# Sums of squares of q and k as two rounded passes instead of one f32 pass

**Trace summary.** The page is one execution under the profiler, slowest core; times in us unless marked ns, Lnnn a source line. Parts: engine busy times, 40 slices in busy tenths (PEclk is TensorE's granted clock), DMA queues, the critical chain, the costliest instruction groups (busy, mean ns, idle before and its releaser), DMA issues.

```text
span 2202.1 us, 31813 instructions
## 1 busy us (share of the span) xinstructions
PE 2170.7 (99%) x13686; PEld 2125.1 (97%) x13686; DVE 727.8 (33%) x1243; ACT 662.6 (30%) x1092; POOL 528.5 (24%) x233
## 2 busy tenths in 40 slices
PE   8999999999999999999999999999999999999998
PEld 6999999999999999999999999999999999999998
DVE  7222253253253253577712421210221121112223
ACT  6333343342343242566711222110110111012221
POOL 0211110111111122222231233431341242144321
PEclk9999999999999999999999999999999999999999
DMA  8123323323322312111111131111111111111132
GB/s 276 55 84 110 97 82 120 100 83 112 106 85 110 117 47 68 44 44 45 40 49 49 60 97 49 48 49 49 39 51 46 42 45 51 46 44 43 49 137 79
DMA packets 56894, 161.99 MB, mean 74 GB/s; under 512 B 8859, under 2 KB 21255, under 8 KB 55699
## 3 DMA queue, kind: packets, MB, share of 16 engines
q1 hardware_dynamic: 56756, 159.97, 22.5%
HBM read 142.22 MB, written 20.09 MB: 74 GB/s over the span
## 4 chain that ended last, share of the span: by engine, by line
PE 94%; DVE 2%; ACT 1%; issue 1%; DMA 1%; POOL 1%; SPq 0%; ACTq 0%; DVEq 0%
PE ps L1404 60%; PE ps L1049 22%; PE pair L1139 2%; PE ps L1057 2%; PE pair L1099 2%; PE ps L1083 2%; PE pair L1123 1%; PE ps L1114 1%; PE ps L1435 0%; PE ps L1066 0%; PE pair L1425 0%; POOL w_lo L1653 0%; DMA wp_raw<-w_pin 0%; PE ps L441 0%; DMA pe_dram<-pe_stage 0%
## 5 line engine op out<-in xcount | busy, mean ns | idle before, releaser
L1653 POOL TENSOR_TENSOR w_lo<-w_raw,w_hi 128x1024 fp32r<-128x1024 f32 (+1 forms) x119 | 289.0, 2429 | 588.8 <-ACT w_hi L1471 588.8
L1049 PE MATMUL ps<-act_lo,w_hi 128*128 128x352 f32 x1056 | 352.5, 334 | 3.1 <-DVE qkt L858 1.8
L1049 PE MATMUL ps<-act_hi,w_lo 128*128 128x352 f32 x1056 | 340.6, 323 | 0.0
L1049 PE MATMUL ps<-act_hi,w_hi 128*128 128x352 f32 x1056 | 339.7, 322 | 0.0
L1404 PE MATMUL ps<-act_lo,w_hi 128*128 128x352 f32 x1536 | 332.4, 324 | 3.2 <-POOL w_lo L1653 3.2
L1404 PE MATMUL ps<-act_hi,w_lo 128*128 128x352 f32 x1536 | 331.1, 323 | 0.0
L1404 PE MATMUL ps<-act_hi,w_hi 128*128 128x352 f32 x1536 | 330.6, 323 | 0.0
L706 POOL TENSOR_TENSOR w_lo<-w_raw,w_hi 128x1024 fp32r<-128x1024 f32 (+1 forms) x44 | 106.2, 2413 | 666.8 <-ACT w_hi L718 666.8
L1404 PEld LDWEIGHTS ps<-act_lo,w_hi 128*128 128x128 f32 x1536 | 261.6, 189 | 3.8 <-POOL w_lo L1653 3.8
L1404 PEld LDWEIGHTS ps<-act_hi,w_lo 128*128 128x128 f32 x1536 | 263.8, 188 | 0.0
L1404 PEld LDWEIGHTS ps<-act_hi,w_hi 128*128 128x128 f32 x1536 | 260.8, 188 | 0.0
(11 more groups left out here) (240 smaller groups left out, 2254.4 us busy)
## 6 DMA issues: line engine op xcount, KB each, us to landing
w_raw<-w_qkv SPq DMA_DIRECT2D x36, 512.0 KB, 4.5
w_raw<-w_up SPq DMA_DIRECT2D x32, 512.0 KB, 3.6
w_raw<-w_down SPq DMA_DIRECT2D x32, 512.0 KB, 3.6
kcache<-kc SPq DMA_DIRECT2D x16, 512.0 KB, 3.9
vcache<-vc SPq DMA_DIRECT2D x4, 2048.0 KB, 8.4
e_bc<-lse_dram SPq DMA_DIRECT2D x12, 528.0 KB, 5.4
x_res<-x_t SPq DMA_DIRECT2D x8, 528.0 KB, 11.1
pe_dram<-pe_stage SPq DMA_DIRECT2D x8, 528.0 KB, 4.6
```

The costliest lines, as they stand in the source:

```text
L1049: ins = pe.matmul(pj[c][:, 0:CH], w[:, b % 2, k], x[:, k, c * CH:(c + 1) * CH], start=k == 0 and x is act_lo, stop=k == KD - 1 and w is w_lo)
L1653: pool.tensor_tensor(w_lo[:, s, 0:nk], w_raw[:, s, 0:nk], w_hi[:, s, 0:nk].bitcast(F32), ALU.subtract).then_inc(S["wlo"], 1)
```

**Old kernel.**

| | before |
|---|---|
| median of 3 runs | 2206.58 us (2204.84 to 2206.73) |
| the profiled execution: its own time, its span | 2204.05 us, 2202.1 us |
| PE (TensorE) busy | 2170.7 us, 99% |
| PEld (weight load, overlaps PE) busy | 2125.1 us, 97% |
| DVE (VectorE) busy | 727.8 us, 33% |
| ACT (ScalarE) busy | 662.6 us, 30% |
| POOL (GpSimd) busy | 528.5 us, 24% |
| PE sums of squares, L1057 | 144 passes (two for each of 72), 54.8 us, 462 ns each |
| idle time of PE just before them | 4.6 us, ended by the square of L724 |
| granted clock of TensorE over 100 to 600 us | 1.00 |

**Task.**

```python
def _rms_norm(x, gain):
    x32 = x.astype(jnp.float32)
    y = x32 * lax.rsqrt(jnp.mean(x32 * x32, axis=-1, keepdims=True) + NORM_EPS)
    return (y * gain.astype(jnp.float32)).astype(x.dtype)
...
    h = _rms_norm(x, g_mix)
    q, k, v, xb, yb, ga, gb = jnp.split(h @ w_in, SPLITS, axis=-1)
    q = _rms_norm(q.reshape(bsz, t, N_HEADS_A, HEAD_DIM), g_q)
    k = _rms_norm(k.reshape(bsz, t, N_HEADS_A, HEAD_DIM), g_k)
    v = v.reshape(bsz, t, N_HEADS_A, HEAD_DIM)
    att, kv_rows = attend(q, k, v)
```

**Modification.** The square is still written as f32, now into one buffer instead of two. ScalarE then copies it into `sq_hi`, rounded to fp32r, VectorE writes the rest `sq - sq_hi` into `sq_lo`, and TensorE adds up two rounded products with a rounded matrix of ones in place of one f32 product. The new `square_rest` stands in VectorE's body directly behind `normalise` of the third before. The square waits for the sum of the third before, since the buffer is single.

```diff
-    sq = alloc("qk_sq", [P, 2, CH])
+    sq = alloc("qk_sq", [P, CH])
     rs = alloc("qk_rs", [P, 2, CH])
+    sq_hi = alloc("qk_sq_hi", [P, CH], F32R)
+    sq_lo = alloc("qk_sq_lo", [P, CH], F32R)
+    ones_r = alloc("ones_r", [P, P], F32R)
...
         def square(s, i):
             n = 6 * s + i
             act.wait_ge(S["proj"], SLOTS * s + i + 1)
-            wait(act, "ssum", n - 1)
-            act.activation(sq[:, n % 2], pj[i % 3][:, 0:CH], ACT.Square).then_inc(S["sq_done"], 1)
+            wait(act, "ssum", n)
+            act.activation(sq[:], pj[i % 3][:, 0:CH], ACT.Square).then_inc(S["sq_done"], 1)
+            act.wait_ge(S["sq_done"], n + 1)
+            act.activation(sq_hi[:], sq[:], ACT.Copy).then_inc(S["sq_hi_done"], 1)
...
         act.wait_ge(S["initp"], 3)
+        act.activation(ones_r[:], ones[:], ACT.Copy).then_inc(S["ones_done"], 1)
...
+        def square_rest(s, i):
+            n = 6 * s + i
+            dve.wait_ge(S["sq_hi_done"], n + 1)
+            wait(dve, "ssum", n)
+            dve.tensor_tensor(sq_lo[:], sq[:], sq_hi[:].bitcast(F32), ALU.subtract).then_inc(S["sq_lo_done"], 1)
...
             lag = lagged(cur, nxt, i, 2)
             if lag is not None and lag[0] < NSTEP and lag[1] < 6:
                 normalise(*lag)
+            lag = lagged(cur, nxt, i, 1)
+            if lag is not None and lag[0] < NSTEP and lag[1] < 6:
+                square_rest(*lag)
...
         def square_sums(s, i):
             n = 6 * s + i
-            pe.wait_ge(S["sq_done"], n + 1)
+            pe.wait_ge(S["ones_done"], 1)
+            pe.wait_ge(S["sq_lo_done"], n + 1)
             wait(pe, "ln_done", n)
-            pe.matmul(pN[:, 0:CH], ones[:], sq[:, n % 2], start=True, stop=True).then_inc(S["ssum"], 1)
+            pe.matmul(pN[:, 0:CH], ones_r[:], sq_lo[:], start=True, stop=False)
+            pe.matmul(pN[:, 0:CH], ones_r[:], sq_hi[:], start=False, stop=True).then_inc(S["ssum"], 1)
```

More of the change, by code:

```diff
@@ L524, in attention @@
     for n in ("w0_loaded w1_loaded whi wlo bias_loaded kc0_loaded kc1_loaded vc_loaded k_stored v_stored lse_stored e_loaded "
-              "att_stored att_loaded att_hi att_lo once init2 initp proj sq_done ssum ln_done rs_done normed v_out vt_psum vt_done ga_out "
+              "att_stored att_loaded att_hi att_lo once init2 initp proj sq_done ssum ln_done rs_done normed ones_done sq_hi_done sq_lo_done v_out vt_psum vt_done ga_out "
               "s_psum newb max_done nmax_done exp_done rcp_done p_norm pt_psum pt_ready o_psum o_ready new_used lt_ready "
```

**After the run.** Run time went up by 1.7%.

| | before | changed |
|---|---|---|
| median, with lowest and highest | 2206.65 us (2204.84 to 2207.17) | 2245.22 us (2234.02 to 2249.5) |
| ratio | | 1.0168, 95% interval 1.0131 to 1.0206 |
| the profiled execution: its own time, its span | 2204.05 us, 2202.1 us | 2234.02 us, 2232.2 us |
| mean granted clock of the profiled execution | 0.996 | 0.986 |
| half-clock stretches in 50 to 790 us, added up | 3.4 us | 51.2 us |

The changed kernel is slower. The half-clock stretches are the times in which the granted clock was at 0.50 instead of 1.00, within 50 to 790 us of the span.

What follows compares the result with a forecast made beforehand. The prediction took TensorE to bound the kernel, busy for 99% of the span. Net step terms of +12, +2 and -6 us summed to +8 us: 2214.5 us, range 2200 to 2224.

Steps and rivals of the forecast that it cites:

- That TensorE bounds the stage: Attention stage: TensorE stands still only a few us, so its work counts in full, other engines' only where sums wait.
- the gain of 0.27 us for each sum: 72 sums of squares on TensorE: two rounded passes take 0.32 us instead of 0.59, freeing 19.4 us in all.
- That copy and subtraction are longer than the room in a quiet step: Between square and sum: about 1 us of added operations against 0.63 us of room, so a few sums keep no gain.
- a net gain of 1 us for each of these steps: The six other steps, lead-in included: put at -1 us each, -6 us in all.
- The three steps that compare the groups' maxima: Attention steps comparing the groups' maxima: put at +0.7 us each, +2 us in all.
- That the subtraction stands behind the normalisation where the groups are combined: VectorE's queue, already late in three combining steps: one sum starts 2.0 us later; +4 us net per step, +12 in all.

**Why the prediction was wrong.**

The forecast was 2214.5 us, 8 us slower, with a range up to 2224; the changed kernel took 2245.2 us, 38.6 us slower. The side was right and the size was not.

**The main cause of the slowdown** is the new subtraction on VectorE that each sum of squares has to wait for. With it left out, and the copy, the single buffer and the rounded passes kept, the kernel took 2203.3 us instead of 2245.2: 41.9 us. In the profile the time that TensorE stood before the sums was 4.6 us before the change, 29.0 with it, and 7.5 without the subtraction; the median of the mean clock was 0.995, 0.982 and 0.990. The other two parts of the change are smaller: the rounded passes put alone into the kernel before gave 12.6 us (2193.7), and the copy on ScalarE with the single buffer took back 9.6 of them (2203.3).

**That TensorE bounds the stage, and the gain of 0.27 us for each sum: right in the trace.** Two rounded passes hold TensorE for 0.32 us (83.71 to 84.03), where the f32 product held it for 0.59, so 72 sums free 19.4 us. But freed TensorE time was not all saved time: with the waits as before, the rounded passes alone saved 12.6 us. The clock can account for the rest: the half-clock time in the attention stage rose from 3.4 to 21.0 us in the profiled executions, which loses 8.8 us of work, and the median of the mean clock fell from 0.995 to 0.9915, an estimated 8 us.

**That copy and subtraction are longer than the room in a quiet step (one that combines no groups): right.** About 1 us was set against 0.63 us of room. The copy took 0.50 and the subtraction 0.53 us, and the sum of such a step waited 0.37 us. But the forecast had a net gain of 1 us for each of these steps, and it did not come: the first three behind the lead-in added 1.0 to 1.1 us each, and the third of them did so although its sums waited 0.43 us in all, less than the 1.6 us that six sums free: it had 3.4 us at half clock. The lead-in and the five quiet steps were put at -6 us and added 8.4. The three steps that compare the groups' maxima were put at +2 us and added 3.8.

**That the subtraction stands behind the normalisation where the groups are combined: right in mechanism.** The forecast put one such sum 2.0 us late; in the profile the rounded copy was ready at 353.55, VectorE came to the subtraction at 355.43, and the sum waited 1.82 us. Such a step was put at +4 us, and the three of them added 6.9, 8.6 and 5.1 us. That wasn't more waiting: +4 us over a gain of 1.6 us means 5.6 us of delays in a step, 17 us in three, and the idle time before their sums grew by 9 us. The three steps had 30.7 us at half clock, which loses 15 us of work; 9 + 15 less the 4.9 us freed is 19 of the 20.6 us that they added.

**What the forecast gave to the queue belongs in part to the length of the chain.** The longest wait of such a step, 2.34 us at its third sum (1.20 before), had nothing ahead of it on VectorE: the subtraction started at 335.22, 0.03 us behind the copy. Estimated from the delays between copy and subtraction, 13 of the 29.0 us of waits come by the place in the queue; the rest is the chain that grew by about 1 us, and the 4.6 us that were there before. No experiment moved the subtraction to another place, so this split stands on the trace alone.

**What was overlooked on VectorE:** the first sum waited 8.03 us (1.01 before), since the subtraction stood behind the chain of decay constants that ends the prologue. It cost less than its length: with this chain moved the wait was 2.18 us and the last sum of the lead-in started 3.3 us earlier, and the kernel's time (2240.3 us) can't be told from that of the change.

**The step that failed is a term that was missing: the clock.** The sum was made at full clock throughout. The forecast was +8 us net of 19.4 us freed, so its costs came to 27.4 us, and the waits at the sums grew by 29.0 - 4.6 = 24.4 us. That these two are close is luck in part: 7.0 of the 24.4 us are at the first sum, which no term had, and the steps that combine had 9 us where 17 were set. In the profiled execution the half-clock stretches grew from 3.4 to 51.2 us; 47.8 us at half speed lose up to 23.9 us of TensorE's work. 24.4 + 23.9 - 19.4 = 28.9 us. The last sum came 32.7 us later and the span grew by 30.1 us. What is missing can be the 0.24 us that each wait cost beyond its idle time (23 waits, 4 before: an estimated 4.6 us). The median execution of the changed kernel took 11.2 us more than the profiled one, at a mean clock of 0.982 instead of 0.986. By the medians of the mean clock, 0.995 before and 0.982 after, the clock's share of the 38.6 us is an estimated 29 us.

What brought the clock down is shown in part, by half-clock times of one execution each. Filling the long waits with spare products cut the half-clock time from 51.2 to 27.3 us, so the waits brought about half of it. The rounded passes without any new wait brought 18 us more than before, and an f32 sum with 4 us more of waits brought 24 us; so a shorter sum and a slightly longer wait each suffice for some. The Trainium skill, in the page "TensorE: Matmul & The Clock Gate", section "A second HAM failure mode: psum-queue depth-cycling", tells of a kernel in which short, frequent idle spells between groups of matmuls made the clock swing between its two levels. The trace agrees as far as waits go: all waits at the sums but the first were of 2.34 us or less, and behind the first the clock still fell at ten places of the attention stage. The kernel with the rounded passes alone had no new idle spells, and its clock fell too. Why a given wait is followed by a half-clock stretch and the next is not stays open; the time with the waits filled (2234.5 us, ratio 1.011 to 1.0155 to before, against 1.0131 to 1.0206) doesn't settle how much of the clock's loss would be saved. At one sum of the steps that combine it was nothing: that sum started at 346.40 after a half-clock stretch, and with the waits filled at 346.21, at full clock and after 1.56 us of waiting, because VectorE's queue set the pace of both.

**What to carry to other kernels.**

An operation put on a lightly used engine costs where the bounding engine waits for it, by the length that it adds to the chain and by its place in the queue, here about half each. Before giving a product of the bounding engine a new input from VectorE (33% busy), look in the timeline at how much room each call has and at what stands ahead of it, at the first one and in the crowded steps above all; its share of busy time tells neither. On a TensorE that hardly stands, put a price on new short waits beyond their length, as here 24 us of waits came with up to 24 us of lost clock in the profiled execution; and take a shorter product at less than the time it frees (12.6 of 19.4 us here).

**What the runs showed of the hardware.**

- A two-pass f32 product with 352 columns held TensorE for 0.59 us, two rounded ones for 0.32 us.
- A wait before a product cost TensorE 0.24 us beyond the idle time of its row: 0.39 us of late start where 0.23 us are listed, and 0.24 us instead of 0.16 to the next product.
- With the f32 sum kept and only the copy and the single buffer added, waits grew by 4 us in all over 72 sums, the half-clock time by 24 us and the profiled execution by 16.7 us (10.4 us at the medians).
- With the rounded passes alone TensorE was busy in 99% of the attention stage (732.33 of 740 us) with no new waits, and still had 21.0 us at half clock; before it was 3.4 us, with a mean clock of 0.992 to 0.996 over its executions against 0.991 to 0.992.
- A half-clock stretch was free at a sum where VectorE set the pace: with the waits filled, at full clock, the sum waited 1.56 us in place of 0.20 us for the same subtraction and started within 0.2 us of the same time.
